# mLSTM mixer: the next chunk's scores and keys ahead of a chunk's products, the state product beside the state update

**Profiler page.** How to read it: one execution, slowest core, us unless ns; L and a number is a source line. 1 busy time by engine, 2 the same in 40 slices (tenths; PEclk the granted TensorE clock), 3 DMA queues, 4 the chain that set the end, 5 groups by cost and what they waited for, 6 DMA issues and landing times. The chain is left out here.

```text
span 1624.0 us, 31391 instructions
## 1 busy us (share of the span) xinstructions
PE 1411.4 (87%) x12439; PEld 1235.6 (76%) x12439; DVE 873.8 (54%) x2622; ACT 525.8 (32%) x1099; POOL 395.9 (24%) x404
## 2 busy tenths in 40 slices
PE   3676899989887898898999989998989899689877
PEld 2566799778776888887787869877878899678646
DVE  5975736464794516354646443646365535634444
ACT  4335433343323422222443333333533423311011
POOL 4222233431001433131210134242200433321001
PEclk7888999979898988897999999898999999879878
DMA  7222123431234231372322423342313325438201
GB/s 186 65 87 68 53 81 105 136 107 58 71 109 125 84 90 58 92 110 60 105 64 82 128 75 106 105 137 64 106 56 112 98 56 131 154 48 192 62 9 56
DMA packets 167177, 149.83 MB, mean 92 GB/s; under 512 B 63440, under 2 KB 155352, under 8 KB 165240
## 3 DMA queue, kind: packets, MB, share of 16 engines
q1 hardware_dynamic: 96312, 76.38, 17.2%
q10 hardware_dynamic: 70720, 71.44, 15.2%
HBM read 124.42 MB, written 23.37 MB: 91 GB/s over the span
## 5 line engine op out<-in xcount | busy, mean ns | idle before, releaser
L1080 POOL TENSOR_TENSOR wlo<-wraw,whi 128x512 fp32r<-128x512 f32 (+1 forms) x224 | 298.8, 1365 | 440.4 <-ACT whi L1124 440.4
L2254 PE MATMUL psum<-whi,hhi 128*128 128x256 f32 (+1 forms) x896 | 279.0, 311 | 37.2 <-DVE r L1539 17.9
L2254 PE MATMUL psum<-wlo,hhi 128*128 128x256 f32 (+1 forms) x896 | 268.2, 299 | 0.0
L2254 PE MATMUL psum<-whi,hlo 128*128 128x256 f32 (+1 forms) x896 | 268.2, 299 | 0.0
L2249 PE MATMUL psum<-hhi,whi 128*128 128x288 f32 (+2 forms) x672 | 231.5, 344 | 2.9 <-DVE hlo L1581 1.6
L2254 PEld LDWEIGHTS psum<-whi,hhi 128*128 128x128 f32 x896 | 187.6, 209 | 45.7 <-issue 42.6
L2249 PE MATMUL psum<-hlo,whi 128*128 128x288 f32 (+2 forms) x672 | 220.9, 329 | 0.0
L2249 PE MATMUL psum<-hhi,wlo 128*128 128x288 f32 (+2 forms) x672 | 220.6, 328 | 0.0
L2254 PEld LDWEIGHTS psum<-wlo,hhi 128*128 128x128 f32 x896 | 187.4, 209 | 0.7 <-issue 0.5
L2254 PEld LDWEIGHTS psum<-whi,hlo 128*128 128x128 f32 x896 | 186.2, 208 | 0.0
L2584 PE MATMUL psum<-wraw,mixT 128*128 128x256 f32 x768 | 177.9, 391 | 3.8 <-DVE xo L2179 3.8
(11 more groups left out here) (340 smaller groups left out, 2300.6 us busy)
## 6 DMA issues: line engine op xcount, KB each, us to landing
wraw<-in_w_in ACTq DMA_DIRECT2D x50, 1024.0 KB, 5.3
wraw<-in_w_out ACTq DMA_DIRECT2D x14, 1024.0 KB, 5.5
x<-xo SPq DMA_DIRECT2D x48, 128.0 KB, 2.3
r<-x SPq DMA_DIRECT2D x10, 512.0 KB, 5.2
r<-in_c_rot SPq DMA_DIRECT2D x4, 1088.0 KB, 7.3
wraw<-in_w_in ACTq DMA_DIRECT2D x4, 1056.0 KB
r<-WTm SPq DMA_DIRECT2D x4, 1024.0 KB, 12.1
r<-VTm SPq DMA_DIRECT2D x4, 1024.0 KB, 5.5
```

What stands on the lines that cost most here:

```text
L1080: nc.gpsimd.tensor_tensor(wlo[:, hslot[b], ks, 0:width], wraw[:, wslot[b], ks, 0:width], whi[:, hslot[b], ks, 0:width].bitcast(F32), ALU.s ...
L2254: mm = nc.tensor.matmul(bank.t[:, 0:width], x[:, kt, c], w[:, sl, kt, 0:width], start=first, stop=last)
```

**Old kernel.**

| what | value |
|---|---|
| time, median of 3 runs (lowest to highest) | 1618.53 us (1616.68 to 1624.61) |
| the profiled execution's own time, and its span | 1625.8 us, 1624.0 us |
| TensorE matmul busy | 1411.4 us, 87% |
| VectorE busy | 873.8 us, 54% |
| ScalarE busy | 525.8 us, 32% |
| GpSimd busy | 395.9 us, 24% |

**Reference program.**

```python
def step(carry, inp):                      # one chunk of up to 128 tokens
    cs, ns, ms = carry
    qc, kc, vc, ic, fc = inp
    cum = jnp.cumsum(fc, axis=-1)
    ...
    s_prev = jnp.exp(w_prev - m_t)
    scores = jnp.einsum('bhtk,bhsk->bhts', qc, kc) * d_mat
    num = s_prev[..., None] * jnp.einsum('bhtk,bhkv->bhtv', qc, cs) + jnp.einsum('bhts,bhsv->bhtv', scores, vc)
    den = s_prev * jnp.einsum('bhtk,bhk->bht', qc, ns) + jnp.sum(scores, axis=-1)
    h = num / jnp.maximum(jnp.abs(den), jnp.exp(-m_t))[..., None]
    m_new = m_t[..., -1]
    w_k = jnp.exp(cum[..., -1:] - cum + ic - m_new[..., None])
    carry_scale = jnp.exp(cum[..., -1] + ms - m_new)
    cs = carry_scale[..., None, None] * cs + jnp.einsum('bhs,bhsk,bhsv->bhkv', w_k, kc, vc)
    ns = carry_scale[..., None] * ns + jnp.einsum('bhs,bhsk->bhk', w_k, kc)
    return (cs, ns, m_new), h
```

**Patch.** The plan of the mLSTM mixer becomes B0(0), B0(1), C(0), B0(2), D(0), C(1), B0(3), D(1), and so on: B0 of a chunk comes one chunk earlier. VectorE's weighing of chunk c+1's scores moves to step C of chunk c, ahead of N(c). `kT`, `y` and 36 columns of `small` get a second copy for odd chunks, and ScalarE waits for `y` of chunk c-2. The product of queries and state leaves the scores' bank; it goes into the bank `upd`, ahead of the product of keys and values there, and both raise one signal. In N the state is updated right after that product is scaled, and no more at the end. The sample chunk keeps its own product.

```diff
@@ -188,6 +188,15 @@
                 out += [((br, n, c), "S")] * (c == NCH)
             out += [((br, n, cs[-1]), "D")]
             return out
+        if br == "ml":
+            out += [((br, n, 0), "B0")]
+            for c in cs:
+                out += [((br, n, c + 1), "B0")] * (c + 1 in cs)
+                out += [((br, n, c - 1), "D")] * (c > 0)
+                out += [((br, n, c), "I")] * (c == NCH)
+                out += [((br, n, c), "C"), ((br, n, c), "N")]
+                out += [((br, n, c), "S")] * (c == NCH)
+            return out + [((br, n, cs[-1]), "D")]
         for c in cs:
             out.append(((br, n, c), "B0"))
             if c:
@@ -444,7 +453,7 @@
                 score_keys.append(s + (0,))
             elif s in mixes and part == "C":
                 sample = s[2] == NCH
-                score_keys += [s + (1,)] * (s[0] == "ml")
+                score_keys += [s + (1,)] * (s[0] == "ml" and sample)
                 upd_keys += [s + ("n",)] * (s[0] == "ml") if sample else [s + ("U",)]
             elif s in mixes and part == "I":
                 upd_keys.append(s + ("inter",))
@@ -583,6 +592,17 @@
         sXf = R2.take(2, NB, 8)
         param_rows = QE.rearrange("p l a t -> p (l a t)")[0:16, 0:5 * P].rearrange("p (k x) -> p k x", k=5)
         dt_pairs = QE.rearrange("p l a t -> p (l a t)")[0:16, 5 * P:5 * P + 2]
+        kT_odd, y_odd = QE[:, 0].rearrange("p a t -> p (a t)"), QE[:, 1].rearrange("p a (h v) -> p (a h) v", v=64)
+
+        def keys_of(s):
+            return kT_odd if s[0] == "ml" and s[2] % 2 else kT
+
+        def y_of(s):
+            return y_odd if s[0] == "ml" and s[2] % 2 else y
+
+        def turned(s):
+            return 36 if s[0] == "ml" and s[2] % 2 else 0
+
         state_rows = QE.rearrange("p l a t -> p (l a t)")[:, 0:6 * P].rearrange("p (k r x) -> p k r x", k=3, r=2)
         Yall, Ys = sG.rearrange("p r q b -> p (r q b)"), sMx[:, 0:HALF]
         two = [v.rearrange("p (a x) -> p a x", a=2) for v in (xt[:, 0, :], xt[:, 1, :], sG.rearrange("p r q b -> p (r q b)"))]
...
@@ -2040,8 +2063,19 @@
                     br, n, c = s
                     T = chunk_len(c)
                     prev = before(mixes, s)
+
+                    def weigh_scores(s):
+                        T = chunk_len(s[2])
+                        if before(mixes, s):
+                            dve.wait_ge(*outb.full.at(before(mixes, s)))
+                        dve.wait_ge(*ex_exp.at(s))
+                        nc.vector.tensor_tensor((ST if s[2] < NCH else STs)[0:T, :, 0:T], ex[0:T, 0:4 * T].rearrange("p (h t) -> p h t", h=4),
+                                                scores.t[0:T, 0, 0:4 * T].rearrange("p (h t) -> p h t", h=4), ALU.mult).then_inc(*scores.free.inc(s + (0,)))
+                        dve.wait_ge(*scores.free.at(s + (0,)))
+                        nc.vector.memset(small[0:1, 60:61], 0.0).then_inc(*st_done.inc(s))
+
                     stt = ST if c < NCH else STs
-                    if prev:
+                    if prev and br == "rt":
                         dve.wait_ge(*outb.full.at(prev))
                     if br == "rt":
                         dve.wait_ge(*scores.full.at(s + (0,)))
@@ -2055,11 +2089,13 @@
                         mask = (C("cneg") if c < NCH else C("cneg_s")).rearrange("p (o t) -> p o t", o=1).broadcast_to([T, 4, T])
                         e4 = ex[0:T, 0:4 * T].rearrange("p (h t) -> p h t", h=4)
                         nc.vector.tensor_tensor(e4, scores.t[0:T, 1, 0:4 * T].rearrange("p (h t) -> p h t", h=4), mask, ALU.add).then_inc(*ex_add.inc(s))
-                        dve.wait_ge(*ex_exp.at(s))
-                        nc.vector.tensor_tensor(stt[0:T, :, 0:T], e4, scores.t[0:T, 0, 0:4 * T].rearrange("p (h t) -> p h t", h=4),
-                                                ALU.mult).then_inc(*scores.free.inc(s + (0,)))
-                        dve.wait_ge(*scores.free.at(s + (0,)))
-                        nc.vector.memset(small[0:1, 60:61], 0.0).then_inc(*st_done.inc(s))
+                        if c == 0:
+                            weigh_scores(s)
+
+                elif s in mixes and part == "C" and s[0] == "ml":
+                    after = s[:2] + (s[2] + 1,)
+                    if after in mixes:
+                        weigh_scores(after)
 
                 elif s in mixes and part in ("I", "S"):
                     br, n, c = s
@@ -2111,17 +2147,27 @@
                     dv = 65 if br == "ml" else 64
                     v_all = {"hg": hv, "rt": rv}.get(br)
                     dve.wait_ge(*outb.full.at(s))
-                    if prev:
-                        dve.wait_ge(*aux.full.at(prev + ("mixed",)))
-                    yf = y[0:T, :, :]
+                    at = mixes.index(s) - (2 if br == "ml" and c > 1 else 1)
+                    if at >= 0:
+                        dve.wait_ge(*aux.full.at(mixes[at] + ("mixed",)))
+                    yf, v0 = y_of(s)[0:T, :, :], turned(s)
                     gate = gate_of[br][0:T, c, :].rearrange("p (h v) -> p h v", h=4)
                     if br == "ml":
                         num = ex[0:T, 0:260].rearrange("p (h v) -> p h v", h=4)
-                        dve.wait_ge(*scores.full.at(s + (1,)))
                         dve.wait_ge(*aux.free.at(s + ("turn",)))
-                        nc.vector.tensor_tensor(num, scores.t[0:T, 0, 0:260].rearrange("p (h v) -> p h v", h=4),
-                                                small[0:T, 4:8].rearrange("p (h o) -> p h o", o=1).broadcast_to([T, 4, 65]), ALU.mult).then_inc(*scores.free.inc(s + (1,)))
-                        dve.wait_ge(*scores.free.at(s + (1,)))
+                        scale = small[0:T, v0 + 4:v0 + 8].rearrange("p (h o) -> p h o", o=1).broadcast_to([T, 4, 65])
+                        if nb == 1:
+                            dve.wait_ge(*upd.full.at(s + ("U",)))
+                            nc.vector.tensor_tensor(num, upd.t[0:T, 130:390].rearrange("p (h v) -> p h v", h=4), scale, ALU.mult).then_inc(*dve_done.inc())
+                            for j in range(2):
+                                nc.vector.scalar_tensor_tensor(S_ml[:, j, :], S_ml[:, j, :], small[:, v0 + 16 + j:v0 + 17 + j], upd.t[:, j * 65:(j + 1) * 65],
+                                                               ALU.mult, ALU.add).then_inc(*(upd.free.inc(s + ("U",)) if j else dve_done.inc()))
+                            dve.wait_ge(*upd.free.at(s + ("U",)))
+                            settle()
+                        else:
+                            dve.wait_ge(*scores.full.at(s + (1,)))
+                            nc.vector.tensor_tensor(num, scores.t[0:T, 0, 0:260].rearrange("p (h v) -> p h v", h=4), scale, ALU.mult).then_inc(*scores.free.inc(s + (1,)))
+                            dve.wait_ge(*scores.free.at(s + (1,)))
                         nc.vector.tensor_tensor(num, num, outb.t[0:T, 0:260].rearrange("p (h v) -> p h v", h=4), ALU.add).then_inc(*outb.free.inc(s))
                         dve.wait_ge(*outb.free.at(s))
 
@@ -2129,7 +2175,7 @@
                         nc.vector.scalar_tensor_tensor(den, ex[0:T, 64:260:65], -1.0, ex[0:T, 64:260:65], ALU.mult, ALU.max).then_inc(*dve_done.inc())
                         nc.vector.scalar_tensor_tensor(yf.rearrange("p h v -> p (h v)").rearrange("p (h v) -> p h v", h=4), mo[0:T, c, :].rearrange("p (h v) -> p h v", h=4), 1.0, num[:, :, 0:64], ALU.add, ALU.mult).then_inc(*dve_done.inc())
                         settle()
-                        nc.vector.tensor_tensor(den, den, small[0:T, 8:12], ALU.max).then_inc(*dve_done.inc())
+                        nc.vector.tensor_tensor(den, den, small[0:T, v0 + 8:v0 + 12], ALU.max).then_inc(*dve_done.inc())
                         settle()
                         nc.vector.reciprocal(den, den).then_inc(*dve_done.inc())
                         settle()
@@ -2149,17 +2195,15 @@
                         nc.vector.scalar_tensor_tensor(yf[:, h, :], src[:, h, :], mv[0:T, h, 0:1], gate[:, h, :], ALU.subtract, ALU.mult).then_inc(
                             *(outb.free.inc(s) if h == 3 and br != "ml" else dve_done.inc()))
 
-                    if nb == 1:
+                    if nb == 1 and br != "ml":
                         dve.wait_ge(*upd.full.at(s + ("U",)))
                         if br == "rt":
                             nc.vector.tensor_tensor(S_rt[:, :], S_rt[:, :], upd.t[:, 0:64], ALU.add).then_inc(*dve_done.inc())
                             settle()
                             nc.vector.tensor_scalar(S_rt[:, :], S_rt[:, :], C("gam")[:, 0:1], None, ALU.mult).then_inc(*upd.free.inc(s + ("U",)))
                         else:
-                            S = S_hg if br == "hg" else S_ml
                             for j in range(2):
-                                dec = hdec[:, c % 2, j, 0:1] if br == "hg" else small[:, 16 + j:17 + j]
```

(36 more changed lines are left out.)

**Estimate beforehand.** The prediction took TensorE to bound the mLSTM stage, idling almost only at the turn of `y`. Even passes plus 8.6 us, odd passes plus 6 us, less 6 us relief, gave plus 8.6 us: 1627 us, range 1610 to 1641 us.

**Effect.** New time over old: 1.0047, so close to no change.

| | before | changed |
|---|---|---|
| median of 21 runs each (lowest to highest), us | 1620.12 (1614.85 to 1631.21) | 1631.79 (1620.22 to 1641.15) |
| ratio to before, 95% interval | | 1.0047 [1.0031, 1.0064] |
| profiled execution, its span, us | 1625.8, 1624.0 | 1632.34, 1630.5 |
| TensorE matmul busy in the profile, us | 1411.4 | 1414.1 |

The changed kernel is slower by about half a per cent: 0.0047 of 1620 us is 7.6 us, the interval 5.0 to 10.4 us. The medians of the table lie 11.7 us apart and the means 8.4 us; what follows goes by the ratio.

The account below looks back on a forecast made before the run.

Parts of the forecast that it names:

- TensorE does not wait for weighed scores: At the products of weighed scores in the mLSTM mixer: no TensorE wait, so earlier scores remove hardly anything from the path.
- 24.1 us behind the scaled keys and 6.1 us behind `y`: TensorE's idle time at the turn of `y` over the run before the change, split by what it waits behind.
- The turn of the last chunk but one in an even pass: Even passes: about 3.4 us of new idle time there, plus 0.9 us at the last turn; 8.6 us for two passes.
- 3 us a pass more: Odd passes: the second chunk's turn loses a piece, the last turn its filler, less the keys' tail; 6 us for two.
- 6 us taken back: VectorE no longer waits for exponentials at the scores step, so normalisation starts sooner; 6 us for that and later absorption.
- Sum plus 8.6 us: Whole kernel: the even and odd passes' added waits less the relief, about 8.6 us slower.
- The other side: VectorE's earlier release more than halves odd passes' 24.1 us behind the keys; about 1608 us; any faster result had chance 0.22.

**Why the prediction was right, and where its terms were off.**

The main cause is the new order of steps. TensorE turns a chunk's finished `y`, which VectorE's normalisation makes from the chunk's products. TensorE's waits at that turn rose from 28.5 us to 38.7 us over the run, and the kernel was slower by a ratio of 1.0047 [1.0031, 1.0064], some 7.6 us. With the old order of steps put back alone, and the second buffers, the shared bank and the early state update kept, the waits were 26.9 us and the ratio 1.0001 [0.9982, 1.002]. With the new order and each turn of `y` moved behind the next chunk's products, the waits were 1.8 us and the ratio 0.9869 [0.984, 0.9897].

The order acts in two ways. It takes TensorE's work away from between products and turn: at the turn of the last chunk but one in the passes without sample tokens (even passes) 3.0 us are left of 9.1 us, and the turn, which didn't wait before, waits 3.87 us. And it brings GpSimd's split of weights beside the normalisation: the second chunk's takes 8.5 us in place of 6.3 us, and its turn waits 1.39 us with the same steps ahead of it as before. How much each is worth was not tested apart. As an estimate from the length of each normalisation in the traces, the GpSimd part is 12.4 of the 38.7 us, against 3.8 of 28.5 us before and 3.9 of 26.9 us with the old order back.

| kernel | waits at the turn of `y`, us | ratio to before |
|---|---|---|
| before | 28.5 | 1 |
| changed | 38.7 | 1.0047 |
| state update back at the end of the normalisation | 35.1 | 1.0037 |
| old order of steps | 26.9 | 1.0001 |
| one turn a pass moved behind the next products | 18.1 | 0.9903 |
| every turn so moved | 1.8 | 0.9869 |

Point by point:

- *TensorE does not wait for weighed scores, so making them earlier gains it little.* Nearly so. The kernel before has two such waits, 0.64 and 1.54 us, which its list names "issue"; the changed kernel has none. With the old order put back there were 6.5 us of them.
- *TensorE's waits at the turn are 24.1 us behind the scaled keys and 6.1 us behind `y`.* Of the 6.1 us, 1.6 us belong to the retention mixer.
- *The turn of the last chunk but one in an even pass loses the next chunk's scores and a projection piece (6.1 us) and waits about 3.4 us; the last turn waits 0.9 us more; 4.3 us an even pass.* The mechanism held. The waits were 3.87 us and 0.67 us more. 1.0 us of the 3.87 us is one VectorE row stretched beside GpSimd. A third wait of 1.39 us at the second chunk was not forecast; it goes with the normalisation that GpSimd's split made 2.2 us longer. That is 5.9 us an even pass. Longer normalisation beside GpSimd is the term that the sum lacked.
- *In passes with sample tokens (odd passes) 3 us a pass more.* This term failed. The last prompt chunk's turn did lose all the work ahead of it (3.1 us), but waited longer in one pass only (4.56 to 7.97 us; 6.39 to 6.06 us in the other). The second chunk's turn was to lose a piece; it had more work ahead of it than before (6.3 in place of 4.7 us, 6.3 in place of 5.8 us), and the waits ahead of the last turn fell. Both passes together changed by -1.8 us.
- *6 us taken back, as VectorE no longer stands for ScalarE's exponentials and the normalisation starts sooner.* VectorE did stand less for them (24.9 us before, 5.7 us after), and at four of the five waiting turns of odd passes the normalisation started 1.1 to 2.7 us sooner behind the products. No run gives a size to this term; longer normalisations beside GpSimd ate up part of it.
- *Sum plus 8.6 us.* Waits rose by 10.2 us and the stages by 10.8 us; the time rose by about 7.6 us. That the sum came so close is luck in part: the even passes cost 11.9 us in place of 8.6 us, the odd ones gave 1.8 us where cost and relief had been set equal, and 4.3 us came back outside the stages for a reason that stays open.
- *The other side, odd passes' waits behind the keys more than halved and about 1608 us.* These waits did halve, from 24.1 us to 11.1 us over the run, but waits behind `y` came up at the same instruction, from 4.4 us to 27.6 us, most of them in turns that had lost the work ahead of them. (Half of 24.1 us off 1618.5 us is 1606 us, not 1608 us, and both lie below the stated range.)

**What to carry to other kernels.**

Where engines walk one order, count for each consumer the work that lies between it and its producer, and compare that with the producer's chain (here 5.4 to 8.5 us of VectorE rows, the longer the more GpSimd works beside them); when one step is moved ahead, the consumers it used to shield lose it, and other engines' work comes to lie beside the chain. A step moved one chunk ahead asks for its counterpart, the turn of the finished chunk, to be moved one chunk back: both together were 1.3% faster than the kernel before, the first alone 0.5% slower. Read such a change at the instructions that wait, over all stages, and not from the length of one stage; a wait that the list names "issue" can be one for a signal, as the 2.2 us for weighed scores were.

**What the runs showed of the hardware.**

Many VectorE rows that read two tiles of SBUF were stretched while GpSimd worked. In the changed kernel's pass 0 the last row of the normalisation took 1.41 us beside GpSimd's split of weights, and 0.42 us in the next chunk without it:

```profile
277.25 5.13 POOL L1100 TENSOR_TENSOR wlo<-wraw,whi 128x512 fp32r<-128x512 f32 x4
277.38 1.41 DVE L2213 TENSOR_TENSOR y<-y,rs 128x256 f32<-128x256 f32 x1 [0.58 <-POOL rs L1125]
...
291.89 0.42 DVE L2213 TENSOR_TENSOR QE<-QE,rs 128x256 f32<-128x256 f32 x1 [0.58 <-POOL rs L1125]
```

Of the 3.87 us that TensorE waited for the first of the two, 1.0 us is this. The Trainium skill, "SBUF — State Buffer", section "SBUF: two separate sides", says that GpSimd and a VectorE instruction with two SBUF inputs take turns at a shared pair of ports, one being blocked for the whole instruction of the other. By that rule the trace agrees: the added 1.0 us is less than one of GpSimd's four instructions (5.13 / 4 = 1.3 us).

TensorE's granted clock weighed as much in a single stage as the change did. Two even passes with the same plan and the same waits, pass 0 and pass 2 of the changed kernel, took 70.0 and 68.0 us, with TensorE busy for 61.86 and 59.84 us at a granted clock of 0.93 and 0.97. In the kernel before, pass 0, a projection piece ran for some 3 us at the lower of the two levels (1.2 in place of 2.4 GHz) though TensorE had been busy for 7 us without a break, 3.2 us of them with the small matmuls of a chunk's scores. The first row is those matmuls, the second the piece; the columns are the stretch, its length, the busy us of PE, PEld, DVE, ACT and POOL, the granted clock (0.50 is the lower level), the DMA share and GB/s:

```profile
253.23:256.47 3.24, 3.24 (x25) 2.55 (x23) 2.87 (x15) 0.00 (x0) 2.16 (x3) 1.00 0.00 0
...
257.10:260.30 3.20, 3.20 (x17) 3.20 (x17) 3.17 (x5) 1.36 (x9) 3.20 (x3) 0.50 0.00 0
```

Among the 21 runs of the changed kernel the clock went from 0.899 (1635.97 us) to 0.916 (1621.96 us), a spread wider than the effect under study. What moves it from run to run was not tried.
